# Attention outputs kept feature-major, with the group norm applied behind the output projection

## The diff under test

Outputs stay feature-major, two heads in a chunk of 128 features. The rows of w_out and of the norm's gain are loaded in the matching order. Group A is copied out with its gain and squared by ScalarE two rounds after the pair's last. For the others VectorE computes the factors at that distance, TensorE spreads them over 64 rows at three rounds, VectorE multiplies at four, and ScalarE squares at six. Sums of squares per token are products of the squares with a column of ones. GpSimd multiplies in the gain. The root of each group is applied when w_out's product is added to x, so w_out is split into 32 units (token tile, half, group), two of which stand in the last rounds. Scores are computed three rounds ahead, in the same two pairs of PSUM banks; exponentials two rounds ahead instead of one.

```diff
-                def turn_back(pp):
-                    pe.wait_ge(s_["oT_rdy"], at("oT_rdy", pp + 1))
...
-                    for t in range(NT):
-                        ins = nc.tensor.transpose(ps[:, 7, t * P:(t + 1) * P], oT[pp % 2][:, t * P:(t + 1) * P], ident)
-                    after(ins, "oT_mm")
-                for U in range(-2, NRD + 3):
-                    if has_scores(U + 2):
-                        scores(U + 2)
+                def spread(U):
+
+                    q = out_no(U)
+                    pe.wait_ge(s_["fac_rdy"], at("fac_rdy", q + 1))
...
+                    for t in range(NT):
+                        for side in range(2):
+                            c = 2 * t + side
+                            ins = mm(ps[HALVES[side], 7, t * P:(t + 1) * P], den2[:, q % 2, c:c + 1].broadcast_to([P, HD]), ident, start=True, stop=True)
+                    after(ins, "oT_mm")
+
+                def group_sums(g):
+
+                    pe.wait_ge(s_["osq_rdy"], at("osq_rdy", 2 * g + 2))
...
+                    for t in range(NT):
+                        for p in range(2):
+                            ins = mm(ps[:, 7, t:t + 1], osq[p][:, t * P:(t + 1) * P], ones[:, 0:1], start=p == 0, stop=p == 1)
+                    after(ins, "osum")
+
+                def unit(n):
+
+                    t, h, g = units[n]
...
+                    if n >= 3:
+                        pe.wait_ge(s_["wo_ev"], at("wo_ev", n - 2))
+                    for p in range(2):
+                        ins = mm(ps[:, n % 3, :], oc[:, 2 * g + p, t * P:(t + 1) * P], w_o[:, 2 * g + p, h * 512:(h + 1) * 512], start=p == 0, stop=p == 1)
+                    after(ins, "wo_mm")
+                for U in range(-3, NRD + SQUARE_AFTER):
+                    if has_scores(U + 3):
+                        scores(U + 3)
                     if 0 <= U < NRD:
                         turn(U)
-                    if ends_pair(U - 2):
-                        turn_back(pair_no(U - 2))
+                    if U == NRD:
+                        pe.wait_ge(s_["logits"], at("logits", upto(plain, NRD - 1)))
+                        unit(0)
+                        unit(1)
+                    if 0 <= U - SPREAD_AFTER and scaled_out(U - SPREAD_AFTER):
+                        spread(U - SPREAD_AFTER)
                     if has_values(U - 1):
                         values(U - 1)
...
-                for k in range(KC):
-                    transposes([xoc[:, t, k::KC] for t in range(NT)], P, G_O[k % 2] + k // 2, k % 2, step=k // 2)
...
+                for n in range(2, NU):
+                    unit(n)
+                    if n == 9:
+                        group_sums(3)
...
-                    if has_exp(U + 1):
-                        probs(U + 1)
-                    if is_stick(U + 2):
-                        stay(U + 2)
...
+                    if has_exp(U + 2):
+                        probs(U + 2)
+                    if is_stick(U + 3):
+                        stay(U + 3)
                     if 0 <= U < NRD:
                         copy_probs(U)
...
-                    after(V.tensor_tensor(xs, xs, ps[:, j % 3, :], ALU.add), "wo_ev")
...
+                    after(V.scalar_tensor_tensor(xs, ps[:, n % 3, :], rs[:, 32 + 4 * t + g:33 + 4 * t + g], xs, ALU.mult, ALU.add), "wo_ev")
...
+                def gain_of(k):
+
+                    pool.wait_ge(s_["osq_rdy"], at("osq_rdy", k + 1))
+                    after(G.tensor_scalar(oc[:, k, :], oc[:, k, :], g_out[:, k:k + 1], None, ALU.mult), "og_rdy")
```

More of the change, by code:

```diff
@@ L174, in build @@
         hTc = hT[:, :].rearrange("p (k t) -> p k t", k=KC)
-        xoc = xo[:, :].rearrange("p (t d) -> p t d", t=NT)
+        oc = xo[:, :].rearrange("p (k t) -> p k t", k=KC)
+        xn = [arena[:, 5 * SLOT + i * D:5 * SLOT + (i + 1) * D] for i in range(2)]
         proj = big[:, 0:NT * COLS].rearrange("p (t c) -> p t c", t=NT)
@@ L208, in build @@
         hidden = [heads[WROWS[c], SL_D + 13, 0:CMP_H] for c in range(2)]
-        otmp = sq[:, 1024:1536].rearrange("p (t s c) -> p t s c", t=NT, s=2)
+        otmp = sq[:, 1024:1536]
         prc = sq[:, 1536:2048].rearrange("p (t h n) -> p t h n", h=4, t=NT)
-        gsq = [sq[:, 2816 + i * 256:3072 + i * 256] for i in range(2)]
+        osq = [sq[:, 2048 + i * T:2560 + i * T] for i in range(2)]
         xe = [b[0:S, i:i + D] for b, i in ((hT, 0), (hT, D), (hT, 3 * D), (sq, D))]
@@ L278, in params @@
             return [
-                (g_out[:, :], of("out_norm").rearrange("o (p k) -> p (o k)", k=KC)),
+                *[(cpos[CMP_L + 2 * g:CMP_L + 2 * g + 2, :].rearrange("p (s c) -> p s c", s=2),
+                   of("out_norm").rearrange("o (g p s c) -> g (o p) s c" if g in (0, 3) else "o (g s p c) -> g (o p) s c", g=4, p=2, s=2)[g])
+                  for g in range(4)],
                 *[(g64[r, c:c + 1], src.rearrange("o p -> p o")) for c, src in enumerate(
@@ L294, in params, with by_chunk @@
             ]
+        def by_chunk(rows, g, side):
+            order = "o (g p s c) n -> s g c (o p) n" if g in (0, 3) else "o (g s p c) n -> s g c (o p) n"
+            return rows.rearrange(order, g=4, p=2, s=2, c=HD)[side, g]
         def late_params(l):
@@ L331, in build @@
         G_LAT = (11, 9)
-        G_O = (13, 12)
-        G_H = (17, 16)
+        G_H = (13, 12)
         def group_of(j):
@@ L339, in build @@
         NORMED = {2: (SWQ, 6, 0), 3: (NQ, 4, 24), 4: (NKS, 2, 40), 5: (NKW, 2, 48)}
-        R_LAT, R_CMP, R_D, R_G, R_O, R_X2 = [NT + i for i in (5, 6, 7, 8, 9, 10)]
+        R_LAT, R_CMP, R_GA, R_D, R_GB, R_GC, R_GD, R_X2 = [NT + i for i in (5, 6, 7, 8, 9, 10, 11, 12)]
+        R_GRP = (R_GA, R_GB, R_GC, R_GD)
         rounds = [(kind, p, i) for kind in ("A", "B") for p in range(2) for i in range(NT)]
@@ L399, in build, with out_no, chunk_of, scaled_out @@
         R_GRP_A, R_GRP_B, R_GRP_C = [last(ends_pair, U) for U in (2 * NT - 1, 4 * NT - 1, NRD - 2 * NT - 1)]
-        GROUP_SUMS = ((R_GRP_A + 5, 2), (R_GRP_B + 5, 4), (R_GRP_C + 4, 10))
+        SUMS_AT = {R_GRP_A + 3: 0, R_GRP_B + 7: 1, R_GRP_C + 9: 2}
+        SPREAD_AFTER, APPLY_AFTER, SQUARE_AFTER = 3, 4, 6
+        OUTS = 2 * 5
+        OUTS_AT_SUMS = (0, 4, 9, OUTS)
+        CHUNK_OF = {"A": 0, "B": 2, "D": 6}
+        def out_no(U):
+            return pair_no(U) - 2
+        def chunk_of(U):
+            return CHUNK_OF.get(rounds[U][0], 4) + rounds[U][1]
+        def scaled_out(U):
+            return ends_pair(U) and rounds[U][0] != "A"
+        def squared_late(U):
+            return ends_pair(U) and rounds[U][0] in ("B", "win", "D")
+        SUM_OUT_OF_BANK = {("B", 0): R_GA, ("slc", 0): R_GB, ("D", 1): R_GC}
+        units = [(t, h, g) for t in (0, 1) for g in range(3) for h in range(2)] + [(0, h, 3) for h in range(2)]
+        units += [(2, h, g) for g in range(3) for h in range(2)] + [(1, h, 3) for h in range(2)]
+        units += [(3, 0, 0), (3, 1, 0), (3, 0, 1)] + [(2, h, 3) for h in range(2)]
+        units += [(3, 1, 1), (3, 0, 2), (3, 1, 2)] + [(3, h, 3) for h in range(2)]
+        NU = len(units)
+        def unit_done(t, h=None, at_most=NU):
+            return max((n + 1 for n in range(at_most) if units[n][0] == t and h in (None, units[n][1])), default=0)
+        TURN_AFTER = {unit_done(0) + 2: 0, unit_done(1) + 1: 1, unit_done(2) + 2: 2}
+        LOGITS_AFTER = {unit_done(0) + 5: 0, unit_done(1) + 4: 1, NU: 2}
         U_SUMD = 2 * NT
@@ L478, in _ @@
                 sp.wait_ge(s_["pv"], at("pv", upto(has_values, R_GRP_C, 1)))
-                load(w_o, a["w_out"][bass.ds(l, 1)].rearrange("o (p k) n -> p (o k) n", k=KC), "wout_in")
+                for g in range(4):
+                    for side, r in enumerate(HALVES):
+                        load(w_o[r, 2 * g:2 * g + 2, :], by_chunk(a["w_out"][bass.ds(l, 1)], g, side), "wout_in")
                 def gate_up_of(e):
@@ L607, in _ @@
                 pe.wait_ge(params_pre, ALL_PARAMS * l + ALL_PARAMS)
-                transposes([cpos[:, :]], P, G_POS[0], 0, kp=CMP_L)
+                transposes([cpos[:, :]], P, G_POS[0], 0, kp=CMP_L + KC)
                 def head_groups(c):
@@ L779, in route_logits @@
                     return ins
[L780 to L791, removed]
+                for n in range(2, NU):
+                    unit(n)
+                    if n == 9:
+                        group_sums(3)
+                    if n + 1 in TURN_AFTER:
+                        t = TURN_AFTER[n + 1]
+                        pe.wait_ge(s_["wo_ev"], at("wo_ev", unit_done(t)))
+                        turn_tile(t, G_H)
+                    if n + 1 in LOGITS_AFTER:
+                        route_logits(LOGITS_AFTER[n + 1])
+                pe.wait_ge(s_["wo_ev"], at("wo_ev", NU))
                 turn_tile(NT - 1, G_H)
@@ L900, in sum_x @@
             def sum_x(t, squares):
-                return A(squares[:, t * D:(t + 1) * D], x[:, t, :], ACT.Square, accum_out=ss[:, t:t + 1])
```

(96 more changed lines are left out.)

136 lines of the change are left out of this document (60 added, 76 removed).

## What the kernel has to compute

```python
def rms_norm(x, g):
    y = x * lax.rsqrt(jnp.mean(x * x, axis=-1, keepdims=True) + EPS)
    return y * g
...
o = jnp.stack([o_a, o_b, o_c, o_d], axis=2)        # each (B, S, 256)
o = rms_norm(o, out_norm.reshape(4, 256)).reshape(B, S, 1024)
x = x + o @ w_out
x = x + hier_moe(rms_norm(x, ffn_norm))            # 32 experts, top 2 of one group
```

## Baseline

| what | value |
|---|---|
| median of 3 runs | 1398.6 us (1394.04 to 1398.74) |
| profiled execution | 1395.12 us, span 1393.3 us |
| granted TensorE clock, mean | 0.931 |
| TensorE busy | 1187.0 us (85%) |
| VectorE busy | 441.9 us (32%) |
| ScalarE busy | 316.2 us (23%) |
| GpSimd busy | 244.0 us (18%) |
| chain that ended last | TensorE 63%, DMA 21%, VectorE 6% |

### Profiler output for the unedited kernel

One profiled execution on the slowest core, in us unless ns is written; L12 is line 12 of the kernel. 1 busy time (PEld: TensorE's weight loads), 2 busy tenths in 40 slices (PEclk: granted clock), 3 DMA queues, 4 the chain that ended last, 5 costly groups with the idle time before them and its releaser, 6 DMA issues.

```text
span 1393.3 us, 17527 instructions
## 1 busy us (share of the span) xinstructions
PE 1187.0 (85%) x6878; PEld 704.9 (51%) x6878; DVE 441.9 (32%) x1019; ACT 316.2 (23%) x923; POOL 244.0 (18%) x219
## 2 busy tenths in 40 slices
PE   7999988896976998778689999888879499988782
PEld 4555555564454554444355556456545355544441
DVE  1012148663124221111140212776521522211113
ACT  3111056673120000000020101576712100000000
POOL 2011002502002222212110200051100022222210
PEclk9999999898987999999989999898989689999997
DMA  8314200036057999999752250000630779999995
GB/s 258 108 45 115 34 1 1 1 121 272 31 197 235 386 377 391 389 384 396 280 189 72 91 103 0 0 1 2 263 130 31 303 267 394 387 382 390 386 372 199
DMA packets 84319, 278.12 MB, mean 200 GB/s; under 512 B 20095, under 2 KB 42623, under 8 KB 66572
## 3 DMA queue, kind: packets, MB, share of 16 engines
q1 hardware_dynamic: 71052, 249.12, 48.1%
q0 software_dynamic: 11456, 21.58, 4.8%
q10 hardware_dynamic: 1728, 6.29, 1.2%
HBM read 271.12 MB, written 23.11 MB: 211 GB/s over the span
## 4 chain that ended last, share of the span: by engine, by line
PE 63%; DMA 21%; DVE 6%; SPq 4%; issue 3%; ACT 2%; POOL 1%; POOLq 0%; DVEq 0%; ACTq 0%
PE ps L588 21%; DMA arena<-in_moe_w_up 18%; PE ps L822 9%; PE ps L784 8%; SPq L466 4%; PE ps L692 4%; PE ps L725 3%; PE ps L710 3%; PE ps L834 3%; PE ps L814 2%; PE ps L560 2%; DVE arena L1284 1%; DMA arena<-expert_out 1%; PE ps L778 1%; PE ps L638 1%
## 5 line engine op out<-in xcount | busy, mean ns | idle before, releaser
L822 PE MATMUL ps<-arena,hT 128*64 128x256 f32 x2048 | 272.1, 400 | 55.7 <-DMA arena<-in_moe_w_up 53.8
L588 PE MATMUL ps<-arena,hT 128*128 128x384 f32 (+1 forms) x896 | 293.2, 488 | 1.8 <-DMA arena<-in_w_in 1.5
L588 PEld LDWEIGHTS ps<-arena,hT 128*128 128x128 f32 x896 | 170.5, 192 | 116.0 <-issue 5.2
L822 PEld LDWEIGHTS ps<-arena,hT 128*64 128x64 f32 x2048 | 137.1, 140 | 163.0 <-DMA arena<-in_moe_w_up 83.3
L893 ACT ACTIVATE sq<-ps 128x128 f32<-128x128 f32 x128 | 35.6, 278 | 503.3 <-PE ps L828 279.6
L1575 POOL DMA_INDIRECT expert_out<-sq,to_row x64 | 64.9, 1014 | 363.4 <-DVE sq L1476 301.5
L1465 DVE TENSOR_TENSOR hT<-ps,g_ffn 128x512 f32<-128x512 f32 x66 | 45.6, 691 | 258.9 <-PE ps L814 258.9
L834 PE MATMUL ps<-arena,sq 128*64 128x512 f32 x512 | 120.8, 592 | 0.9 <-ACT sq L893 0.9
L784 PE MATMUL ps<-arena,hT 128*128 128x512 f32 x256 | 112.3, 594 | 1.8 <-ACT hT L893 1.8
L893 ACT ACTIVATE arena<-ps 128x512 f32<-128x512 f32 (+4 forms) x234 | 93.2, 446 | 80.9 <-PE ps L710 22.1
L1515 POOL TENSOR_TENSOR rs<-ss,neghalf 128x8 f32<-128x8 f32 (+4 forms) x14 | 36.9, 2637 | 338.6 <-DVE ss L1117 338.6
(11 more groups left out here) (213 smaller groups left out, 1101.9 us busy)
## 6 DMA issues: line engine op xcount, KB each, us to landing
arena<-in_moe_w_gate SPq DMA_DIRECT2D x64, 1024.0 KB, 22.0
arena<-in_moe_w_up SPq DMA_DIRECT2D x64, 1024.0 KB, 26.2
arena<-in_moe_w_down SPq DMA_DIRECT2D x64, 1024.0 KB, 25.6
arena<-in_w_in SPq DMA_DIRECT2D x12, 1536.0 KB, 8.0
arena<-in_w_out SPq DMA_DIRECT2D x2, 4096.0 KB, 13.5
arena<-expert_out SPq DMA_DIRECT2D x8, 1024.0 KB, 7.9
arena<-in_nsa_cmp_w SPq DMA_DIRECT2D x4, 1024.0 KB, 14.6
expert_in<-arena ACTq DMA_DIRECT2D x8, 512.0 KB, 2.8
```

The source lines that it names most:

```text
L588: ins = mm(ps[:, t, 0:n], hTc[:, k, t * P:(t + 1) * P], win[c % 2][:, k, 0:n], start=k == 0, stop=k == KC - 1)
L822: ins = mm(ps[c * S:(c + 1) * S, 2 + s % 2, 0:FH].rearrange("p (g f) -> p g f", g=2), xeT[s % 2][:, k, :], ring_gu[s % NRING][:, :, k, c * ...
```

## Expected

The prediction took TensorE to bound the kernel where the change acts. Per layer it summed -18.3 + 2 + 3.7 + 4.4 - 4 = -12.2 us, -24 us for both layers, giving 1375 us, range 1360 to 1390.

## On the chip

New time over old: 1.0078, so slower.

The changed kernel took 1406.6 us (median of 14 runs, 1400.4 to 1412.2) against 1395.9 us for the kernel before in the same comparison: a ratio of 1.0078, 95% interval 1.0064 to 1.0092. It is about 11 us slower; 1375 us was predicted. The profiled execution has a span of 1406.3 us at a mean granted clock of 0.934.

The account below looks back on a forecast made before the run.

Parts of the forecast that it names:

- the gap before w_out goes: Between the last value products and w_out: TensorE's idle 18.3 us go in each layer, as w_out begins with finished, unnormed groups.
- evictions of w_out's products: Start of w_out: 32 evictions replace 8 and stay behind TensorE except around the first ones, an estimated +2 us per layer.
- the slack of the exponentials: Softmax rounds: scores three rounds ahead give the exponentials a round of slack, taking part of the stalls, -4 us per layer.
- its strongest way to the other side: Softmax rounds: exponentials wait for a turn ahead of ScalarE's copies, 0.8 us in each of 34 rounds, about 1410 us; slower 0.04.
- TensorE's added work: Softmax rounds, per layer: ten spreads replacing twelve turn-backs, +3.7 us, and four sums of squares at 1.09 us, +4.4 us.

## Afterwards

### Why the prediction was wrong

The forecast was 1375 us; 1406.6 us were measured, where the kernel before took 1395.9. One step held nearly, three failed.

**Held, with a different remainder: the gap before w_out goes.** Between the last value products and w_out TensorE had stood idle for the norm and then transposed the outputs. The forecast was 18.3 us less a layer for this, and 2 us given back to evictions of w_out's products. From the last turn to the first pass of w_out it was 19.6 us and is 3.1 us: 16.5 us less in each layer. What is left is no eviction: it is a wait for w_out's load (2.2 and 2.4 us), and with a fast load the stretch is 0.7 us. No wait of w_out's passes for an eviction of 0.3 us or more shows in this trace, so the 2 us were not seen.

**Failed: the slack of the exponentials, counted as -4 us a layer.** The prediction expected that a third round of distance would take up stalls, such as one of 4.5 us. That stall stayed (5.1 us in layer 1), and new ones came. With scores three rounds ahead and exponentials two, ScalarE computes the exponentials of round U+2 ahead of its copies of round U's transposed probabilities. Those exponentials write the buffers that the turn of round U (the transposes of its probabilities) reads, so they wait for it, and the next turn waits for the copies. TensorE's turns waited 12 to 13 us a layer for ScalarE, where it was 0.6 us in the kernel before. In the trace of the changed kernel, layer 0 (PE L749 are turns, ACT hT exponentials, ACT arena<-ps copies):

```profile
321.21 0.38 PE L749 MATMUL ps<-con,hT 128*128 128x128 f32 x2
321.58 0.61 ACT L959 ACTIVATE hT<-hT,mrow 128x384 f32<-128x384 f32 x1 [1.21 <-PE ps L749]
...
322.79 0.90 ACT L959 ACTIVATE arena<-ps 128x128 f32<-128x128 f32 x3
323.19 0.63 PE L749 MATMUL ps<-con,hT 128*128 128x128 f32 x4 [0.57 <-ACT arena L959]
...
324.10 0.72 ACT L959 ACTIVATE hT<-hT,mrow 128x512 f32<-128x512 f32 x1
...
324.81 0.71 ACT L959 ACTIVATE hT<-hT,mrow 128x512 f32<-128x512 f32 x1
...
325.51 0.65 ACT L959 ACTIVATE arena<-ps 128x256 f32<-128x256 f32 x2
326.03 0.85 PE L749 MATMUL ps<-con,hT 128*128 128x128 f32 x6 [1.84 <-ACT arena L959]
```

ScalarE waited 1.21 us for the turn at 321.21 us, computed two exponentials, made the copies (from 322.79), and only behind the first of these came the turn at 323.19. In the next round of the loop two exponentials (324.10 and 324.81) stand ahead of the copies (325.51), and the turn behind them waited 1.84 us. With the copies put ahead of the exponentials and nothing else changed, the turns waited 1.7 us a layer and TensorE's idle time in the rounds fell from 21.7 to 15.3 us a layer.

The prediction had named this loop as its strongest way to the other side, and gave all slower outcomes 0.04. The mechanism was right and its size, 0.8 us in each of 34 rounds or 27 us a layer, was four times the 6 to 7 us of idle time that it cost. Its 1410 us do not follow from its own terms either: 27 us a layer on top of the forecast sum of -12.2 give about 1429 us. That 1410 lies near the measured 1406.6 is luck.

In the kernel before, the third round of distance changed nothing that can be measured (ratio 0.9987, 0.9970 to 1.0004): waits for ScalarE came and waits for VectorE went, and the profile had a higher granted clock.

**Failed: the load of w_out, which was left out of the sum.** Feature-major outputs want w_out's rows in another order, so the load became eight transfers of 64 partitions each. It moves at 205 GB/s, where the kernel before had 385 in its last rounds, and in every run with transfers into 64 partitions w_out's first pass came 22.6 to 23.5 us after their issue. The pages give number, size and median time from issue to landing of single transfers, before and then after, where eight a layer stand one behind the other:

```profile
arena<-in_w_out SPq DMA_DIRECT2D x2, 4096.0 KB, 13.5
```

```profile
arena<-in_w_out SPq DMA_DIRECT2D x16, 512.0 KB, 12.4
```

Before, a load of 13.5 us lay hidden under the rounds and the gap; with the gap gone, its end is what w_out waits for whenever the rounds keep pace.

**Mis-sized: TensorE's added work, 8.1 us a layer.** The forecast was ten spreads (the products that lay factors over 64 rows) and four sums of squares at 1.09 us each, less twelve turn-backs of 0.60. A sum of squares takes 1.95 us: its passes stream one column but load 128 x 128 weights, and they come 0.12 us apart, where the passes with 128 x 64 weights and 128 columns that gave the price come 0.07 apart. Spreads took 1.09 us at the full clock, as priced, and up to 1.98 where it was low. In the kernel with two rounds ahead and one load, which has neither of the two faults above, these lines alone are busy 20.6 us a layer, and the turn-backs had taken 8.2 us (0.69 each): 12.3 us for the 8.1. Over all lines TensorE is busy there 8.9 us a layer longer in the rounds and 5.6 us in the w_out stage than in the kernel before: 14.5 us against 8.1, of which about 1 us is the last pair's values, which moved behind the first units of w_out. That stage now holds values, a spread and two sums, 1.09 + 1.09 + 1.95 + 1.84 = 6.0 us, between the units.

**The main cause.** 16.5 us were gained in each layer at the gap, and 21.0 us lost: 10.1 in the rounds up to the load, 3.4 in the last eight, 7.5 in the w_out stage. TensorE's added work takes most of the gain and stays in every version. What makes the kernel slower, not faster, is a pair of faults that hide each other: the order on ScalarE (exponentials ahead of copies) and the slow load. Undone alone they gave little: 1402.2 us with scores two rounds ahead, 1403.5 us with ScalarE's copies first, 1404.8 us with the load in one transfer. Measured against the kernel before on the same chip, these are ratios of 1.0048, 1.0052 and 1.0069 where the change as it stands has 1.0078: 1 to 4 us each. Undone together they gave ratios of 0.9950 (two rounds ahead and one transfer, 1387.0 us) and 0.9936 (copies first and one transfer, 1384.8 us), about 18 and 20 us below the change as it stands. From the issue of the load to w_out's first pass run two things side by side: the load, 23 us when slow, and the last rounds, 20 us with the loop and 16 to 17 us without. Mend the rounds and w_out waits for the load; mend the load and it waits for the rounds. Mending both by the first way took 23.2 to 17.7 us, 2 x 5.5 = 11 us of the 18; the rest lies in the earlier rounds and the w_out stage (1.9 and 1.7 us a layer in the profiles).

Even then the change was worth 7 to 9 us, not 24. The 4 us a layer that were to come from slack and did not, and the 4.2 us a layer by which spreads and sums cost more than priced, make 16 us in two layers, which is about the difference. That work was not taken out by itself in any run; it is read from the busy times of the versions. Why the loop costs more in the changed kernel than in the kernel before with three rounds ahead was not settled: waits of turns and values for ScalarE are 14.8 us in either layer of the changed kernel, and 13.7 and 10.7 in the other.

The versions with the fast load keep w_out's rows in the old order, so their product is not the reference's. That a kernel with the right product reaches the 7 to 9 us is therefore not shown. Two ways to it were not tried. For groups A and D the needed order puts consecutive rows into all 128 partitions, so transfers of the fast kind would be possible there. And w_out's first unit waits for all eight transfers, although it reads only what two of them bring.

### What to carry to other kernels

When work that stood between two stages is taken away, list what ended hidden behind it: here a transfer's landing time, which no wait in the old trace showed. When a new layout splits a transfer, price it again. Before deepening a pipeline by a round, write down for each in-order engine which of its instructions waits for this round's product and what stands behind it in the same queue; put the short copy that another engine needs first. If one mended wait gives nothing and a new one of the same length stands at the same place, mend both in one run before dropping either.

### What the runs showed of the hardware

**Transfers into half the partitions ran at half the rate.** In the last rounds of layer 0, eight transfers of 0.5 MB into 64 partitions moved 210 GB/s with 8 KB runs and 205 with 4 KB runs, with the DMA engines 93 to 95% busy; eight of the same size over 128 partitions moved 385 with the weights queued behind them, as one transfer of 4 MB did (383 to 391). The Trainium skill, DMA: Bandwidth & Descriptors, section "Rules for kernel authors", says of two transfers to disjoint partition halves "Don't bother — they serialize", and advises one transfer over 128 partitions; the traces agree, 205 to 210 against 385 GB/s. The same section's advice of at least 1 MiB in a transfer was not needed here: 0.5 MB reached the rate of 4 MB.

**After a short wait the granted clock was low in some cases and full in others.** Weight loads of the first units of w_out in the changed kernel, layer 0, after 2.17 us without a matmul and a stretch of turns with waits:

```profile
334.93 0.34 PEld L805 LDWEIGHTS ps<-arena 128*128 128x128 f32 x1 [0.52 <-issue]
335.79 0.34 PEld L805 LDWEIGHTS ps<-arena 128*128 128x128 f32 x1 [0.52 <-issue]
...
337.74 0.19 PEld L805 LDWEIGHTS ps<-arena 128*128 128x128 f32 x1 [0.24 <-issue]
338.17 0.19 PEld L805 LDWEIGHTS ps<-arena 128*128 128x128 f32 x1 [0.24 <-issue]
```

They follow each other at 0.86 us, then at 0.43: the levels of 1.2 and 2.4 GHz. The first eight passes of w_out took 5.24 us here. They took 5.87 us after 5.65 us of idle time (two rounds ahead, slow load) and 3.70 us with no wait ahead of them (two rounds ahead, fast load). But in layer 1 of the changed kernel they took 3.67 us after a wait of 2.44 us. The Trainium skill, TensorE: Matmul & The Clock Gate, section "What's actually happening", lists the same two levels, the lower one for an idle array; the 0.86 and 0.43 us agree with the two levels. The loop of the rounds costs clock too: the same 140 passes of the last eight rounds were busy 17.25 us with the exponentials first (granted clock 0.92) and 15.32 with the copies first (1.00). So a wait of TensorE can cost more than its own length, and the same code took 113.8 to 119.1 us for the rounds from one layer or execution to another.
